# Value pages of a paged cache are requested by ScalarE instead of SyncE

## The chip, the cores and the metric

The kernel runs on one core of a Trainium2 chip. A core has TensorE (PE: matmuls, and weight loads PEld), VectorE (DVE), ScalarE (ACT), GpSimd (POOL) and SyncE (SP, which only requests transfers here), each working through its own list of instructions in order. They meet in semaphores: a wait holds its engine, and all that stands behind it in that engine's list, until a count is reached. The metric is the device time of one launch in microseconds (us). The time before is 1519.34 us, the median of three runs (1517.31 to 1521.70).

## The reference

One transformer step runs over a prompt of 1024 rows and, with the same weights, over 8 sample rows that attend to a paged cache of 4096 past positions. Cut to what matters:

```python
def fox_sample(q, k_new, v_new, logf_new, cache_k, cache_v, cache_logf, page_table):
    k_past = cache_k[page_table].reshape(DB, P, N_HEADS, HEAD_DIM)   # 8 samples x 32 pages of 128 rows
    v_past = cache_v[page_table].reshape(DB, P, N_HEADS, HEAD_DIM)
    ...                                                              # append the new k, v; cumulate log f
    s = jnp.einsum('bqhd,bkhd->bhqk', q, k_all) * HEAD_DIM ** -0.5
    s = s + (Fh[..., P:, None] - Fh[..., None, :])
    p = jax.nn.softmax(s, axis=-1)
    out = jnp.einsum('bhqk,bkhd->bqhd', p, v_all)

def finish(x, attn, pool, w_o, ln1_g, ln1_b, w_gate, w_up, w_down, ln2_g, ln2_b):
    mix = jnp.einsum('bsc,cd->bsd', jnp.concatenate([attn, pool], axis=-1), w_o)
    x1 = layer_norm(DEEPNORM_ALPHA * x + mix, ln1_g, ln1_b)
    hid = jax.nn.silu(x1 @ w_gate) * (x1 @ w_up)                     # 2816 hidden columns
    return layer_norm(DEEPNORM_ALPHA * x1 + hid @ w_down, ln2_g, ln2_b)
```

## The kernel before, in words

The kernel first does the prompt's projections and attention, then its output product, and then, from about 564 us to 1400 us, its feed-forward stage. In this last stage the attention of the 8 samples over the cache is woven in between the matmuls of the feed-forward products. The rest, to 1520 us, is the samples' own feed-forward part, which streams its weights.

**Units and segments.** The order of the stage is written out in units `u`, from 0 to 527. A unit is six matmuls of 512 columns on PE. Hidden columns come in 22 tiles `f` of 128. Segment `G f` (8 units) makes the gate product of a tile, `U f` (8 units) its up product, and `D j` (16 units) adds the down product of tiles 2j and 2j+1. The order is G0 U0 G1 U1 G2 D0, then U2 G3 U3 G4 D1, and so on. Every weight tile arrives raw in `WR`, ACT casts it to a high part (`tile_hi`, L899), POOL subtracts to get the low part (`rest`, L688), and only then may PE use it. After G f, ACT applies silu (`silu`, L931). After U f, DVE multiplies gate and up (L1774), ACT casts the product (`hidden_hi`, L935), and DVE subtracts for the low part (`hidden_lo`, L1778).

**Samples.** Sample `b` owns the 62 units from 62b on, and `o` is the unit within it. Eight chunks of 4 value pages are used in pairs by PE at o = 9, 24, 39 and 54 (`values`, L1301; L1299 adds the new position). Meanwhile POOL multiplies the key pages of the next sample by its query (L681), and DVE sums them (L1600). At o = 1 to 8 the softmax is formed: maximum (PE L1286, DVE L1740 to L1743), exponential (ACT L939, L940), sums (DVE L1748, L1750), denominator (PE L1290). At o = 57 DVE scales the finished sample (`own_heads`, L1761), and PE turns it into columns at o = 59 (`to_columns`, L1309).

**Orders within a visit.** Each engine's list is made by one loop over the units. For ACT a unit holds, in this order: silu, tile_hi, hidden_hi, the exponentials. For DVE: gate times up, hidden_lo, additions of the down product, the samples' work.

**Requests.** SP requests all weight tiles, key pages and value pages. The key and value pages are in two rings of two buffers (`KR`, `VR`). `pages` first reads four page numbers from SBUF into registers (`value_load`, L436), then waits until the ring's buffer is free, then issues four transfers of 256 KB (L441). For values the wait is `v_used`, which PE raises after each chunk. Two chunks are requested together, two units behind their use: o = 11, 26, 41, 56. The first two chunks of the first sample are requested before the loop, at L537 and L538.

Of the kernel before, what the change touches and what calls it, by code (L numbers as in the profile page):

```python
# [37 lines left out]
NB = 8  # L38
H = 8
HD = 64  # L40
AW = H * HD
# [5 lines left out]
CH = 4  # L47
NCH = NPAGE // CH
POOL_PAGES = 320
# [76 lines left out]
VLOAD = tuple(o + 2 for o in VALUES)  # L126
# [67 lines left out]
def build(nc, t):  # L194
    ctx = ExitStack()
    with ctx:
        def sb(name, shape, dt=F32):
            return ctx.enter_context(nc.sbuf_tensor(name, shape, dt))

        def sem(name):  # L200
            return ctx.enter_context(nc.semaphore(name))
# [42 lines left out]
        page = sb("page_sb", [1, NB * NPAGE], I32)  # L244
# [105 lines left out]
        VR = [AR[:, n * 2 * D:(n + 1) * 2 * D] for n in (2, 3)]  # L350
# [66 lines left out]
        v_ld = [sem("v_ld0"), sem("v_ld1")]  # L417
        k_mul, k_red, v_used, bank6_zero = sem("k_mul"), sem("k_red"), sem("v_used"), sem("bank6_zero")
# [14 lines left out]
        def _(sp):  # L433
            def pages(n, ring, slot, cache, done, used=None, count=None):

                numbers = [sp.value_load(page[0:1, bass.ds(n * CH + j, 1)], min_val=0, max_val=POOL_PAGES - 1)  # L436
                           for j in range(CH)]
                if used is not None:
                    sp.wait_ge(used, count)
                for j, p in enumerate(numbers):  # L440
                    sp.dma_start(ring[slot][:, j * AW:(j + 1) * AW],  # L441
                                 cache[bass.ds(p, 1), :, :].rearrange("a p n -> (a p) n")).then_inc(done[slot], 16)
# [54 lines left out]
            def weight_tile(e):  # L497
                kind, f, _ = WORDER[e]
                if e >= WS:
                    sp.wait_ge(ffn_lo, e - WS + 1)  # L500
                sp.dma_start(WR[:, raw_weight(e), :], weight_source(kind, f)).then_inc(ffn_ld[raw_weight(e)], 16)
# [47 lines left out]
            def stream_tile(n):  # L549
                if n < 2:  # L550
                    sp.wait_ge(k_red, NB * NCH)
                elif n < TS:
                    sp.wait_ge(v_used, NB * NCH - 1)
                else:
                    sp.wait_ge(t_used, n - TS + 1)
                sp.dma_start(TR[n % TS], t["ws"][n]).then_inc(t_ld[n % TS], 16)

            for u in range(LAST):
                b, o = divmod(u, WIN)
                for e in range(WS, len(WORDER)):  # L560
                    if WORDER[e - WS][2] + 3 == u:
                        weight_tile(e)
                if u == (NB - 2) * WIN + KRED[-1] + 2:
                    stream_tile(0)
                    stream_tile(1)
                if u == (NB - 1) * WIN + VLOAD[-1]:
                    stream_tile(2)
                    sp.wait_ge(v_used, NB * NCH)
                    sp.dma_start(xs1, t["xs"]).then_inc(e_ld, 16)
                if u == MIX + 1:  # L570
                    sp.wait_ge(ffn_lo, len(WORDER))
                    sp.dma_start(sg, t["ln1_g"].to_broadcast([NB, D])).then_inc(e_ld, 16)
                    sp.wait_ge(am_full, NB)
                    sp.dma_start(sbeta, t["ln1_b"].to_broadcast([NB, D])).then_inc(e_ld, 16)
                for n in range(TS, len(STREAM)):
                    if SUNIT[STREAM[n - TS]] + 1 == u:
                        stream_tile(n)
                if u == TURN1 - 1:
                    sp.dma_start(LG2, t["ln2_g"].to_broadcast([P, D])).then_inc(ln2_ld, 16)
                    sp.dma_start(LB2, t["ln2_b"].to_broadcast([P, D])).then_inc(ln2_ld, 16)  # L580
                if u == TSTART:
                    sp.wait_ge(e_x1, 1)
                    for dst, src in ((sg, t["ln2_g"]), (sbeta, t["ln2_b"])):
                        sp.dma_start(dst, src.to_broadcast([NB, D])).then_inc(e_vec_ld, 16)
                if b >= NB:
                    continue
                for c in range(NCH):
                    n = (b + 1) * NCH + c
                    if o == KLOAD[c] and b + 1 < NB:
                        pages(n, KR, n % 2, t["cache_k"], k_ld, k_red, n - 1)  # L590
                for c in range(2, NCH + 2):
                    n = b * NCH + c
                    if o == VLOAD[c // 2 - 1] and n < NB * NCH:
                        pages(n, VR, n % 2, t["cache_v"], v_ld, v_used, n - 1)
                if o == Q_LOAD and b + 2 < NB:
                    sp.wait_ge(k_mul, (b + 2) * NCH)
                    sp.dma_start(QB[:], q_d[b + 2:b + 3, :].to_broadcast([P, AW])).then_inc(qb_ld, 16)
                if o == G_LOAD and b + 2 < NB:
                    sp.wait_ge(m_max, b + 2)
                    sp.dma_start(GB[:].rearrange("p t h -> p (t h)"), G_d[b + 2]).then_inc(gb_ld, 16)  # L600
# [117 lines left out]
        def _(act):  # L718
# [186 lines left out]
            def rows_hi(v):  # L905
                act.wait_ge(tb_full, T["x1", v] + 1)
                act.copy(XH[:, :, v * P:(v + 1) * P], TB.rearrange("p (k n) -> p k n", k=KC)).then_inc(x1_hi, 1)

            def rows_alpha(v):
                act.wait_ge(x1_hi, v + 1)  # L910
                act.mul(ACC[:, v, :], ACC[:, v, :], ALPHA).then_inc(n1_alpha, 1)
# [16 lines left out]
            def silu(f):  # L928
                act.wait_ge(g_full, f + 1)
                act.wait_ge(hl_done, f)  # L930
                act.activation(GU, PSM[:, 0:2, :].rearrange("p a n -> p (a n)"), ACT.Silu).then_inc(silu_done, 1)  # L931

            def hidden_hi(f):
                act.wait_ge(gu_done, f + 1)
                act.copy(R2[:, 2 * (f % 2), :], GU).then_inc(hh_done, 1)  # L935

            def exponentials(b):
                act.wait_ge(m_sub, b * 2 + 2)
                act.activation(PR[:], PR[:], ACT.Exp).then_inc(m_exp, 1)  # L939
                act.activation(PN[0:NB, :], lsub[:], ACT.Exp).then_inc(m_exp, 1)  # L940

            def normalize(i):
                if i < RT:
                    act.wait_ge(n2_var, i + 1)
                    act.activation(sd[:, i, 0:1], sd[:, i, 1:2], ACT.Sqrt).then_inc(n2_sd, 1)
                if i >= 1:
                    v = i - 1
                    act.wait_ge(n2_rs, v + 1)
                    act.activation(ACC[:, v, :], ACC[:, v, :], ACT.Identity, scale=rs[:, v, 0:1],
                                   bias=rs[:, v, 1:2]).then_inc(n2_y, 1)  # L950

            def sample_root(n):
                act.wait_ge(e_var, n)
                act.activation(sd[0:NB, RT, 0:1], sd[0:NB, RT, 1:2], ACT.Sqrt).then_inc(e_sd, 1)
# [20 lines left out]
            for u in range(LAST):  # L975
                b, o = divmod(u, WIN)
                if u > 0 and u in TURN_U:
                    rows_hi(TURN_U[u])
                if u in (1, 5, 9):
                    rows_alpha(TURN_U[u - 1])  # L980
                for f in range(FT):
                    if END["G", f] == u:
                        silu(f)
                for e in range(2, len(WORDER)):
                    if WORDER[e][2] == u:
                        tile_hi(e)
                for f in range(FT):
                    if END["U", f] + 1 == u:
                        hidden_hi(f)
                if o == EXPONENT and b < NB:  # L990
                    exponentials(b)
                if u >= NORM2 and u % 2 == 0 and (u - NORM2) // 2 <= RT:
                    normalize((u - NORM2) // 2)
                if u == SQRT1:
                    sample_root(1)
                for g in range(TGROUPS):
                    if SUNIT["G", g, 0 if 4 * g + 4 > FT else 1] + 1 == u:
                        sample_gate(g)
                    if SUNIT["S", g, 0] + 1 == u:
                        sample_silu(g)  # L1000
# [1005 lines left out]
```

## Time and profile before

| | |
|---|---|
| median of three runs | 1519.34 us |
| the profiled execution, its own time | 1522.9 us |
| its span, from first to last instruction | 1520.7 us |
| PE busy over the span | 91% |
| DVE, POOL, ACT busy | 48%, 35%, 23% |
| mean granted clock of PE | 0.947 of full speed |
| transfers, mean over the span | 166 GB/s |
| chain that ended last, by engine | PE 78%, DVE 10%, DMA 5%, issue 3%, ACT 2% |

A span is one execution seen by the hardware profiler. The chain that ended last is followed back from the last instruction: at each step to what released it. The share of an engine in the chain is therefore the time in which it set the pace, and a busy share alone is not.

### The profile page before, as it was taken

Reading aid. Unit: us, or ns where it says so; the run is one execution under the profiler, and the core shown is the slowest. Engines: PE = TensorE matmul, PEld = TensorE weight load, DVE = VectorE, ACT = ScalarE, POOL = GpSimd, SP = SyncE. Lnnn points to the kernel's source line nnn. Section 1 sums busy time; section 2 is a strip of 40 time slices with the busy share of each in tenths; the row PEclk is TensorE's granted clock in tenths of the full one; section 3 lists DMA queues with packets and bytes.
Section 4 is the critical chain, followed back from the end, with each engine's and each line's share of the span. In section 5 each row is a group of like instructions: output and inputs, shape, how many; then the busy total and the mean of one; then the engine's idle time right before and its main releaser. Section 6 shows DMA issues by size and latency. Waiting matters only on the chain.

```text
span 1520.7 us, 21098 instructions
## 1 busy us (share of the span) xinstructions
PE 1384.2 (91%) x7585; PEld 1097.4 (72%) x7585; DVE 737.0 (48%) x1014; ACT 354.6 (23%) x514; POOL 534.7 (35%) x203
## 2 busy tenths in 40 slices
PE   7999999999984879999999999999899999998774
PEld 5898989988884867767767677777677777756422
DVE  4745354444659653545354745553554442225702
ACT  3534343533400232021211111212111112112300
POOL 1110000022134327456467365664564652120500
PEclk9999999999997989999999999999999999999756
DMA  7312011010553337666766577666575763424895
GB/s 248 108 56 70 28 57 41 29 49 1 169 191 105 128 116 231 228 199 192 242 191 222 171 246 229 198 225 218 175 230 190 243 248 112 152 106 147 302 347 211
DMA packets 103175, 252.90 MB, mean 166 GB/s; under 512 B 12576, under 2 KB 13985, under 8 KB 97688
## 3 DMA queue, kind: packets, MB, share of 16 engines
q1 hardware_dynamic: 99776, 240.68, 47.7%
q0 software_dynamic: 3296, 10.88, 2.1%
q8 instruction: 60, 0.98, 0.3%
q14 instruction: 43, 0.35, 0.1%
HBM read 241.89 MB, written 9.86 MB: 166 GB/s over the span
## 4 chain that ended last, share of the span: by engine, by line
PE 78%; DVE 10%; DMA 5%; issue 3%; ACT 2%; POOL 1%; SPq 0%; DVEq 0%; ACTq 0%; POOLq 0%
PE PSM L1261 30%; PE PSM L1279 15%; PE PSM L1031 11%; PE PSM L1301 4%; PE PSM L1097 4%; DMA AR<-ws 4%; PE PSM L1044 3%; PE PSM L1083 2%; PE PSM L1207 2%; PE PSM L1350 1%; PE PSM L1363 1%; DVE SC L1600 1%; PE PSM L1240 1%; DMA WR<-xT 1%; PE PSM L1378 1%
## 5 line engine op out<-in xcount | busy, mean ns | idle before, releaser
L681 POOL TENSOR_TENSOR AR<-AR,QB 128x2048 f32<-128x2048 f32 x64 | 300.2, 4699 | 121.7 <-DMA AR<-cache_k 109.1
L688 POOL TENSOR_TENSOR WL<-WR,WH 128x1024 fp32r<-128x1024 f32 x55 | 136.0, 2473 | 336.7 <-ACT WH L899 336.7
L1261 PE MATMUL PSM<-XH,WH 128*128 128x512 f32 x672 | 216.6, 404 | 0.0
L1261 PE MATMUL PSM<-XL,WH 128*128 128x512 f32 x672 | 212.8, 398 | 0.0
L1261 PE MATMUL PSM<-XH,WL 128*128 128x512 f32 x672 | 212.6, 398 | 0.0
L1600 DVE TENSOR_REDUCE SC<-AR 128x32 f32<-128x2048 f32 x64 | 145.8, 2279 | 109.8 <-POOL AR L681 109.8
L1787 DVE TENSOR_TENSOR ACC<-ACC,PSM 128x512 f32<-128x512 f32 x176 | 118.3, 683 | 133.6 <-PE PSM L1279 133.4
L1261 PEld LDWEIGHTS PSM<-XH,WH 128*128 128x128 f32 x672 | 123.4, 189 | 48.8 <-issue 22.2
L899 ACT CAST WH<-WR 128x1024 fp32r<-128x1024 f32 x55 | 57.5, 1047 | 413.6 <-PE PSM L1261 212.0
L1279 PE MATMUL PSM<-R 128*128 128x512 f32 x528 | 150.4, 393 | 0.0
L1261 PEld LDWEIGHTS PSM<-XH,WL 128*128 128x128 f32 x672 | 127.6, 190 | 30.4
L1261 PEld LDWEIGHTS PSM<-XL,WH 128*128 128x128 f32 x672 | 127.4, 190 | 30.2
L1279 PE MATMUL PSM<-WH,R 128*128 128x512 f32 x352 | 141.2, 401 | 4.4 <-DVE R L1778 3.8
L1031 PE MATMUL PSM<-XH,WH 128*128 128x344 f32 x384 | 135.0, 352 | 0.0
L1031 PE MATMUL PSM<-XL,WH 128*128 128x344 f32 x384 | 124.4, 324 | 0.0
L1031 PE MATMUL PSM<-XH,WL 128*128 128x344 f32 x384 | 124.4, 324 | 0.0
L1279 PEld LDWEIGHTS PSM<-R 128*128 128x128 f32 x528 | 99.9, 189 | 21.6
L1774 DVE TENSOR_TENSOR AR<-AR,PSM 128x1024 f32<-128x1024 f32 x22 | 26.8, 1220 | 138.5 <-PE PSM L1261 126.7
L1279 PEld LDWEIGHTS PSM<-WH,R 128*128 128x128 f32 x352 | 66.6, 189 | 32.8 <-DVE ACC L1787 9.7
L839 ACT ACTIVATE AR<-AR,negm 128x128 f32<-128x128 f32 (+3 forms) x64 | 49.7, 776 | 163.2 <-DVE negm L1525 163.2
L1567 DVE TENSOR_SCALAR AR<-PSM,rinv 128x64 f32<-128x64 f32 x64 | 18.1, 283 | 134.6 <-PE PSM L1097 134.6
L1031 PEld LDWEIGHTS PSM<-XH,WH 128*128 128x128 f32 x384 | 74.3, 193 | 2.1 <-issue 1.0
(245 smaller groups left out, 2143.2 us busy)
## 6 DMA issues: line engine op xcount, KB each, us to landing
AR<-cache_k SPq DMA_DIRECT2D x256, 256.0 KB, 3.4
AR<-cache_v SPq DMA_DIRECT2D x256, 256.0 KB, 3.4
AR<-ws SPq DMA_DIRECT2D x37, 1024.0 KB, 7.1
WR<-ffn SPq DMA_DIRECT2D x66, 512.0 KB, 4.3
WR<-w_in SPq DMA_DIRECT2D x16, 512.0 KB, 3.7
WR<-w_o SPq DMA_DIRECT2D x5, 1024.0 KB, 5.1
WR<-xT SPq DMA_DIRECT2D x8, 512.0 KB, 5.6
AR<-negF_d SPq DMA_DIRECT2D x8, 512.0 KB, 3.8
```

The lines of the kernel that those rows point to most:

```text
L681: pool.tensor_tensor(keys, keys, QB[:].rearrange("p (o n) -> p o n", o=1).to_broadcast([P, CH, AW]), ALU.mult).then_inc(k_mul, 1)
L688: pool.tensor_tensor(lo, WR[:, raw_weight(e), :], hi.bitcast(F32), ALU.subtract).then_inc(ffn_lo, 1)
L839: act.activation(L[x % 2][:, 0:w], L[x % 2][:, 0:w], ACT.Exp, scale=-1.0, bias=negm[:, x % 2:x % 2 + 1], accum_out=rsum[:, x % 2:x % 2 + 1 ...
L899: act.copy(weight_slot(kind, f)[0], WR[:, raw_weight(e), :]).then_inc(ffn_hi, 1)
L1031: ins = pe.matmul(third(n, m), w[a][:, tile_slot(n), k * P:(k + 1) * P], x[b][:, k, m * TH:(m + 1) * TH], start=(k == 0 and (a, b) == PART ...
L1044: ins = pe.transpose(TB[:, i * P:(i + 1) * P], src(i), ident[:])
L1097: ins = pe.matmul(ob[:, 0:HD], PT[v % 2][:, kt * P:(kt + 1) * P], VN[p % 2][:, kt * P + hh * HD:kt * P + hh * HD + HD], start=(kt == 0), s ...
L1261: ins = pe.matmul(out[:, hc], (hi, lo)[a][:, k * P:(k + 1) * P], x[b][:, k, hc], start=(k == 0 and n == 0), stop=(k == KC - 1 and n == 2))
L1279: ins = pe.matmul(PSM[:, 2 + n % 4, :], R2[:, 2 * r + a, i * P:(i + 1) * P], w[b][:, half * HALF:(half + 1) * HALF], start=(r == 0 and m = ...
L1301: ins = pe.matmul(PSM[32 * j:32 * j + H, 6, :], PR[:, c * CH + j, :], VR[c % 2][:, j * AW:(j + 1) * AW], start=(c == 0), stop=last, skip_g ...
L1600: dve.tensor_reduce(SC[:, c * CH:(c + 1) * CH, :].rearrange("p j h -> p (j h)"), KR[c % 2].rearrange("p (a n) -> p a n", n=HD), AX.X, ALU. ...
L1787: dve.tensor_tensor(cols, cols, PSM[:, 2 + n % 4, :], ALU.add).then_inc(d_free, 1)
```

## The change

The loop of SP no longer holds the value pages. A function `value_pages` on ACT does the same, with the same page numbers, the same waits, the same buffers and the same units. In ACT's list a visit stands last in its unit (before the norms of the end). Key pages and weights stay on SP.

```diff
@@ SyncE, in the loop over units @@
-                for c in range(2, NCH + 2):
-                    n = b * NCH + c
-                    if o == VLOAD[c // 2 - 1] and n < NB * NCH:
-                        pages(n, VR, n % 2, t["cache_v"], v_ld, v_used, n - 1)
@@ ScalarE @@
+            def value_pages(n):
+
+                numbers = [act.value_load(page[0:1, bass.ds(n * CH + j, 1)], min_val=0, max_val=POOL_PAGES - 1)
+                           for j in range(CH)]
+                act.wait_ge(v_used, n - 1)
+                for j, p in enumerate(numbers):
+                    act.dma_start(VR[n % 2][:, j * AW:(j + 1) * AW],
+                                  t["cache_v"][bass.ds(p, 1), :, :].rearrange("a p n -> (a p) n")).then_inc(v_ld[n % 2], 16)
@@ ScalarE, in the loop over units, behind exponentials(b) @@
+                for c in range(2, NCH + 2):
+                    n = b * NCH + c
+                    if b < NB and o == VLOAD[c // 2 - 1] and n < NB * NCH:
+                        value_pages(n)
```

There are 62 chunks in 31 visits of two, so 248 page numbers and 248 transfers go from SP's list to ACT's. Two places in ACT's list matter below. The line numbers of the changed kernel are 4 lower here than those of the same code before.

The first place is the list of ACT ahead of the first silu (unit 12). `XH` and `ACC` are the last prompt rows of the norm, the table load and ACTIVATE are the silu of tile 0, and the casts are of weight tiles, G1 first. Before:

```order
L907 CAST XH<-PSM 128x8x128
L911 ACTIVATE ACC<-ACC 128x1024
L931 ACT_TABLE_LOAD
L931 ACTIVATE AR<-PSM 128x1024
L899 CAST WH<-WR 128x1024 x3
```

Now, at the same place of ACT's list, the end of the visit of unit 11 stands ahead of the silu:

```order
L944 DMA AR<-cache_v 128x512
L944 ISA
L944 DMA AR<-cache_v 128x512
L927 ACT_TABLE_LOAD
L927 ACTIVATE AR<-PSM 128x1024
L895 CAST WH<-WR 128x1024 x3
```

The first visit of 32 rows (8 page numbers, 8 transfers) came in between the norm's last rows and the silu with its table load.

The second place is the list of ACT at the end of segment U12 (units 304 and 305). `WH<-WR` and `R<-WR` are the casts of weight tiles U13 and D13, `R<-AR` is `hidden_hi` of tile 12, the ACTIVATE ahead is silu 12 and the one behind is silu 13. Before:

```order
L931 ACTIVATE AR<-PSM 128x1024
L899 CAST WH<-WR 128x1024 x3
L899 CAST R<-WR 128x1024
L935 CAST R<-AR 128x1024
L931 ACTIVATE AR<-PSM 128x1024
L899 CAST WH<-WR 128x1024
```

Now the same place reads, at its beginning (the casts of WH are two here, since the visit of unit 289 stands behind the first of the three):

```order
L895 CAST WH<-WR 128x1024 x2
L895 CAST R<-WR 128x1024
L940 TENSOR_LOAD page_sb
L940 ISA x2
L940 TENSOR_LOAD page_sb
```

Behind the two casts the visit begins. It ends 32 rows later, still on ACT, and only then comes `hidden_hi`:

```order
L944 ISA
L944 DMA AR<-cache_v 128x512
L944 ISA
L944 DMA AR<-cache_v 128x512
L931 CAST R<-AR 128x1024
L927 ACTIVATE AR<-PSM 128x1024
```

The visit of unit 304 came between the casts of the weight tiles U13 and D13 and the cast `hidden_hi` of tile 12. It is the only visit that stands between a segment's end and its `hidden_hi`.

## Rows read from the trace of the kernel before

**Rows 1.** Busy time in the stretch 579 to 1360 us (columns: us, engines, PEclk, DMA, GB/s)

```profile
579.00:1360.00 781.00, 764.93 (x3548) 567.58 (x3546) 362.64 (x359) 126.20 (x132) 413.53 (x117) 0.99 0.62 201
```

**Rows 2.** Waits of PE and PEld, 580 to 1360 us: total, times, longest

```profile
PE PSM L1290 <- DVE PND L1750: 13.9, 4, 5.3
PE PSM L1309 <- DVE AR L1761: 1.3, 1, 1.3
...
PEld PSM L1299 <- DMA AR<-cache_v: 0.8, 1, 0.8
```

**Rows 3.** Value-page transfers on SP, all of them: ns min/median/max

```profile
L441 SPq DMA_DIRECT2D AR<-cache_v x256: 332/333/1161, 499.2 to 1327.6; - x128
```

**Rows 4.** Page-number reads on SP, all of them: ns min/median/max

```profile
L436 SPq TENSOR_LOAD <-page_sb x512: 260/266/483, 395.8 to 1325.4; - x171
L436 SPq FUSED_REGOPS  x512: 147/147/177, 396.3 to 1325.7; - x171
```

**Rows 5.** Timeline of SP, 1036 to 1047 us: start, us, what

```profile
1036.56 0.33 SPq L597 DMA_DIRECT2D QB<-q_d  x1
1039.30 7.34 SPq L441 DMA_DIRECT2D AR<-cache_v  x8
```

**Rows 6.** Timeline of ACT, 1042 to 1046 us

```profile
1042.45 1.06 ACT L899 CAST WH<-WR 128x1024 fp32r<-128x1024 f32 x1 [12.95 <-PE PSM L1261]
1043.41 1.04 ACT L899 CAST R<-WR 128x1024 fp32r<-128x1024 f32 x1
1044.36 1.04 ACT L935 CAST R<-AR 128x1024 fp32r<-128x1024 f32 x1
```

**Rows 7.** Timeline of DVE, 1045 to 1048 us

```profile
1045.43 1.64 DVE L1778 TENSOR_TENSOR R<-AR,R 128x1024 fp32r<-128x1024 f32 x1 [1.75 <-ACT R L935]
1046.99 0.74 DVE L1761 SCALAR_TENSOR_TENSOR AR<-PSM,rden,blkmask_sb 128x512 f32<-128x512 f32 x1
```

**Rows 8.** Timeline of PE at the columns of sample 4

```profile
1047.79 1.05 PE L1309 MATMUL PSM<-ones,AR 128*128 128x1 f32 x8 [1.27 <-DVE AR L1761]
```

**Rows 9.** End of an idle time of PE; stretches behind two such, with PEclk

```profile
563.72 0.79 PE L1240 MATMUL PSM<-XH,WH 128*128 128x512 f32 x1 [7.68 <-DVE XL L1639]
...
563.70:569.00 5.30, 5.28 (x22) 2.20 (x22) 2.32 (x2) 0.00 (x0) 1.43 (x1) 0.60 0.65 199
1047.80:1051.20 3.40, 3.40 (x16) 2.67 (x16) 0.17 (x1) 0.00 (x0) 1.48 (x1) 0.70 1.01 334
```

**Rows 10.** Timelines of SP, ACT, POOL and PE around unit 12

```profile
568.47 6.16 SPq L441 DMA_DIRECT2D AR<-cache_v  x8
...
558.20 1.28 ACT L931 ACT_TABLE_LOAD   x1
573.53 1.03 ACT L931 ACTIVATE AR<-PSM 128x1024 f32<-128x1024 f32 x1 [14.05 <-PE PSM L1240]
574.45 1.98 ACT L899 CAST WH<-WR 128x1024 fp32r<-128x1024 f32 x2
...
575.57 4.77 POOL L688 TENSOR_TENSOR WL<-WR,WH 128x1024 fp32r<-128x1024 f32 x2 [10.44 <-ACT WH L899]
...
578.91 0.63 PE L1261 MATMUL PSM<-XH,WH 128*128 128x512 f32 x2
```

**Rows 11.** Timeline of ACT, 673 to 685 us

```profile
673.90 1.04 ACT L899 CAST WH<-WR 128x1024 fp32r<-128x1024 f32 x1
684.18 1.06 ACT L899 CAST WH<-WR 128x1024 fp32r<-128x1024 f32 x1 [9.24 <-PE PSM L1261]
```

**Rows 12.** Timelines of POOL and DVE at the start of sample 5

```profile
1062.58 9.06 POOL L681 TENSOR_TENSOR AR<-AR,QB 128x2048 f32<-128x2048 f32 x2
...
1062.73 4.50 DVE L1750 COPY PD<-psum_row 128x32 f32<-128x32 f32 x1
1067.14 4.54 DVE L1750 COPY PND<-PN 8x32 f32<-8x32 f32 x1
```

**Rows 13.** Transfers issued by POOL at L635: ns min/median/max

```profile
L635 POOL DMA_DIRECT2D k_p<-AR x4: 885/895/927, 62.2 to 275.7; - x4
```

## The prediction, made before the changed kernel was run

> **What bounds the kernel now.** I read the page first, and in it the chain that ended last: 78% of it is PE, and the transfers in it are mostly the weight stream of the samples at the end, which the change does not touch. The pages of cached values are requested and used between 564 and about 1340 us, so I then asked for the busy time of that stretch. From 579 to 1360 us PE is busy for 764.93 of 781 us, and ACT for 126.20 [rows 1]. The list of waits of the same stretch says for what PE waits: 13.9 us for the sums of the softmax, 1.3 us for DVE at the columns, and 0.8 us in a single wait for value pages [rows 2]. So value pages arrive in time now, and the time that SP spends on them is on nobody's path. What can be gained is small, and the question is whether ACT, which feeds PE through weight casts, silu and hidden_hi, can carry the visits without being late.
>
> **The price of a visit.** The trace has no page request on ACT, so the price comes from SP. A transfer takes 0.333 us there [rows 3]. A page number takes 0.266 us to read and 0.147 us for the address [rows 4]. Four of them end to end are seen once between two requests: the query's transfer ends at 1036.56 + 0.33 = 1036.89 us and the value pages start at 1039.30, which leaves 2.4 us [rows 5]. From its first transfer to its last a visit of eight takes 6.16 us, with the second group of numbers inside [rows 10]. So a visit costs 6.2 us where its first four numbers are read during the wait for PE, and 2.4 + 6.2 = 8.6 us where the ring is already free. As bounds I take nothing at all (ACT's own work not being held) below, and above the transfer that POOL issues, 0.895 us [rows 13], so 8 x (0.895 - 0.333) = 4.5 us more a visit. I take SP's price, since it is the same operation with the same operands.
>
> The Trainium skill (DMA: Bandwidth & Descriptors, section Latency and other measured facts) gives the read of a number into a register a floor of about 600 ns. SP's own record of that instruction is 266 ns [rows 4], so the measurement decides for SP. If the page's figure held on ACT, an estimate by it would make each number 0.33 us dearer: 1.3 us for the four that place one below still pays, 2.7 us for the eight of place two, and a sum of 15.4 us instead of 11.4.
>
> **What is removed.** SP loses 31 visits. Nobody on PE's path waited for what stood behind them in SP's list: behind a visit stand key pages, which wait for DVE's sums of the ring's last use, and weight tiles, which wait for POOL's subtraction. So I cost their earlier issue at nothing. What covers it is the work of PE itself [rows 1]. One wait goes: the 0.8 us for value pages [rows 2], since there SP asked for key pages first. That is -0.8 us.
>
> The Trainium skill (DMA: Bandwidth & Descriptors, section Issuing engines are not separate DMA queues) says that transfers from several engines share the same 16 DMA engines, so that a second issuing engine saves only the time of issuing. That speaks against this change: by it the transfers would land no sooner, and the gain would end at the -0.8 us above.
>
> **What is added on ACT.** I laid all 31 visits against ACT's own records of the old trace. A visit can start when its engine's list has reached it and PE has used the old chunk. Then I asked what ACT has next. In most visits ACT is idle for longer than the visit takes. A typical tight one starts behind the cast of 673.90 us, which ends at 674.94; with 8.6 us it is over at 683.5, and the next cast runs at 684.18 [rows 11]. Five or six visits reach 0.2 to 1.5 us into ACT's next piece (casts of tiles D4, G7, U15, the silus 6 and 14), but the weight tile in question is used 8 to 40 units later, a unit being 1.4 us, so these cost nothing. If that cover were gone they would cost what they overlap. Two places remain.
>
> **Place one, unit 12.** The visit of unit 11 can issue when SP does now, at 568.47 us, and ends at 574.63 [rows 10]. Silu 0 ran at 573.53. Its table load ran long ahead, at 558.20, but stands behind the visit in the new list (first order pieces above). So silu 0 can start at 574.63 + 1.28 = 575.91 instead of 573.53, 2.4 us later. Behind it stand the cast of weight tile G1 (0.9 us later) and POOL's subtraction, which started at 575.57 and takes 4.77 / 2 = 2.4 us for the first of its two tiles. It ended at 577.96, and PE began G1 at 578.91 [rows 10]. Now it ends at 580.4. PE is late by 1.5 us.
>
> **Place two, units 304 to 307.** This one carries most of the sum. At the end of segment U12 ACT casts two weight tiles (1042.45 and 1043.41) and then does hidden_hi at 1044.36, when DVE's product had been ready for a while [rows 6]. DVE's subtraction follows at 1045.43, and behind it in DVE's list the scaling of sample 4 at 1046.99 [rows 7]. PE waits for that one at unit 307: its columns start at 1047.79, after an idle time of 1.27 us [rows 8]. There is no slack left in this chain. In the new list the visit of unit 304 stands right between the casts and hidden_hi (second order pieces). The ring is free by then, so the whole 8.6 us falls in. hidden_hi starts at about 1053.0, DVE's scaling at 1055.6, the columns at 1056.4. PE is late by 8.6 us. Queued behind the waiting columns on PE is the whole product of tile 13, so nothing hides it. POOL and DVE get no chance to catch up on something that PE wants later either, as PE's next waits come from the same chain.
>
> **The clock behind an idle time.** After 7.68 us of idle PE was granted 0.60 of full speed for 5.30 us, between its two levels of 1.2 and 2.4 GHz, which loses 0.40 x 5.30 = 2.1 us. After 1.27 us of idle it was 0.70 for 3.40 us, a loss of 1.0 us [rows 8, 9]. Place one gets a new idle time of 1.5 us: +1.0. Place two lengthens one of 1.27 us to 9.9 us: 2.1 instead of 1.0, +1.1.
>
> **The sum.** -0.8 + 1.5 + 1.0 + 8.6 + 1.1 = +11.4 us. The profiled execution took 1522.9 us, 2.2 more than its span and 3.6 more than the median of the runs. Its successor should take 1534.3 us; the median 1519.3 + 11.4 = 1530.7 us. With nothing held on ACT the sum is -0.8, so 1518.5 us. With POOL's price both places grow by 4.5 us: 1539.7 us.
>
> **The rivals.**
> *ACT's requests are nearly free (no change).* If ACT's list passes a visit in little time, both places vanish and 1518.5 us is left. For it: SP is an engine with nothing else to do, and no record tells that ACT works alike. Against it: the page numbers must be in registers before a transfer can be issued, and the list is worked through in order, so at the least the reads stand. For the median to stay within 0.3% (4.6 us), a visit would have to be under about 4 us.
> *The softmax sums come free (faster).* At the start of sample 5 POOL's multiplications run from 1062.58 for 9.06 us, and DVE's two copies of 32 columns take 4.50 and 4.54 us beside them, where such a copy's size asks for a fraction [rows 12]. PE waits 5.3 us for the second [rows 2]. They missed a free stretch by 0.15 us (1062.73 against 1062.58). If the shifted requests let DVE come ahead of POOL here, the 5.3 us go, and with them a loss of clock between the 1.0 and 2.1 us of [rows 9], say 1.7, and the same may happen at the three other such waits, 13.9 us in all [rows 2]. With the requests nearly free, this gives 1519.3 - 0.8 - 7.0 = 1511.5 us; it decides from a shift of 0.2 us on. Against it: POOL's multiplication stands behind a weight tile that comes from the same ACT cast as the exponentials, so both shift together, and ACT has no visit between them. With the two places as priced, even this ends at 1523.7 us.
> *ACT's requests cost like POOL's (slower still).* 1539.7 us as above. At this price several visits of [rows 11] overlap their next piece by 4 us, still inside the cover of 8 units and more. For it speaks only that no row excludes it. Transfers on SP took up to 1.161 us where others were in flight [rows 3], and two requesters now meet more often.
> *The change doesn't do what it says.* The order of the lists shows all 248 transfers on ACT, so this is left out.
>
> **How the numbers follow.** Forecast 0.62, nearly free 0.17, faster 0.09, slower still 0.12. The predicted median is 1530.7 us. The range runs from 1518.5 us, the sum without ACT's price, to 1539.7 us; below it lies mostly the faster case, above it a tail of the last. 0.3% (4.6 us) is about what can be told from no change here. Of the forecast 0.60 is slower by more than that and 0.02 within; the last case is slower; of the nearly free case 0.14 is no change, 0.02 slower and 0.01 faster; of the faster case 0.08 is faster, 0.01 no change. Sums: faster 0.09, same 0.17, slower 0.74.
>
> **What would show it.** Right: ACT has transfer records of about 0.33 us from about 568 us on; in the profile after, hidden_hi of tile 12 starts about 9 us behind the cast of D13's end, and PE's wait for DVE at the columns (L1309 before) is about 10 us instead of 1.3; a wait of about 1.5 us at the first unit of G1; the other waits of PE as before. Wrong: a visit on ACT far from 6.2 or 8.6 us; a PE wait for value pages; the waits for the softmax sums changed by more than 3 us in all; or a place beside these two where PE waits for casts.

## The result, and the profile of the changed kernel

The changed kernel takes 1525.33 us (median of 20 runs, 1519.53 to 1529.46), the kernel before 1519.08 us beside it (20 runs, 1512.88 to 1525.37). The ratio is 1.0036 with a 95% interval of 1.0023 to 1.0049, so the change costs 3.5 to 7.4 us, 6.25 us by the medians. The sign is the forecast one, but the size is about half of the 11.4 us. The question of this part is where the other 5 us are.

The head of the page of the changed kernel: its span, the busy time of each engine, the chain that ended last by engine, and the row of the value transfers (KB each, median us from issue to landing).

```profile
span 1523.7 us, 21100 instructions
PE 1383.3 (91%) x7585; PEld 1097.8 (72%) x7585; DVE 732.2 (48%) x1014; ACT 354.7 (23%) x514; POOL 531.8 (35%) x203
...
PE 74%; DVE 11%; DMA 7%; issue 3%; ACT 2%; POOL 1%; ACTq 1%; SPq 0%; DVEq 0%; POOLq 0%
...
AR<-cache_v ACTq DMA_DIRECT2D x248, 256.0 KB, 4.4
```

The same row of the page of before:

```profile
AR<-cache_v SPq DMA_DIRECT2D x256, 256.0 KB, 3.4
```

The engines' shares are as before. Requested by ACT, a transfer lands 4.4 us after its issue instead of 3.4, so none is quicker by itself. ACTq, the sequencer of ACT, is new in the chain with 1%. The busy times of the stretch of [rows 1] in the changed kernel:

```profile
579.00:1360.00 781.00, 760.56 (x3517) 567.17 (x3516) 354.71 (x358) 124.44 (x131) 407.49 (x116) 0.98 0.59 200
```

PE is busy for 4.4 us less in the same 781 us. Now the price of a request, in the lines grouped by operation (ns min/median/max, first and last start):

```profile
L944 ACTq DMA_DIRECT2D AR<-cache_v x248: 339/340/1319, 565.0 to 1325.9; - x124
...
L940 ACTq TENSOR_LOAD <-page_sb x248: 271/277/476, 553.6 to 1323.7; - x124
```

A transfer takes 0.340 us on ACT and a page number 0.277 us, against 0.333 and 0.266 on SP [rows 3, 4]. SP's price was a good choice. The waits of PE from 570 to 1370 us (total, times, longest):

```profile
PE PSM L1299 <- DVE PND L1759: 12.5, 4, 5.3
PE PSM L1318 <- DVE AR L1770: 7.6, 1, 7.6
...
PE PSM L1270 <- POOL WL L684: 1.4, 1, 1.4
```

They answer to [rows 2]. The wait at the columns of unit 307 grew from 1.3 to 7.6 us and one for POOL at the first unit of G1 is new with 1.4 us: both forecast places are there. The waits for the softmax sums are 12.5 instead of 13.9 us.

**Place one** in the timeline of the changed kernel, ACT first, then POOL and PE (start us, busy us, engine, line, operation, and the idle time before it):

```profile
564.99 6.03 ACTq L944 DMA_DIRECT2D AR<-cache_v  x8
...
572.40 1.03 ACT L927 ACTIVATE AR<-PSM 128x1024 f32<-128x1024 f32 x1
...
574.43 4.74 POOL L684 TENSOR_TENSOR WL<-WR,WH 128x1024 fp32r<-128x1024 f32 x2 [12.87 <-ACT WH L895]
...
576.97 0.70 PE L1270 MATMUL PSM<-XH,WH 128*128 128x512 f32 x2 [1.36 <-POOL WL L684]
```

The visit ends at 571.02, 1.28 us of table load follow, and silu 0 starts at 572.40. PE waits 1.36 us for POOL, where 1.5 was forecast. **Place two**, ACT, then DVE, then PE:

```profile
1037.60 1.04 ACT L895 CAST R<-WR 128x1024 fp32r<-128x1024 f32 x1
1039.00 6.23 ACTq L944 DMA_DIRECT2D AR<-cache_v  x8
1045.27 1.04 ACT L931 CAST R<-AR 128x1024 fp32r<-128x1024 f32 x1 [6.63 <-issue]
...
1047.49 0.74 DVE L1770 SCALAR_TENSOR_TENSOR AR<-PSM,rden,blkmask_sb 128x512 f32<-128x512 f32 x1
...
1048.29 1.87 PE L1318 MATMUL PSM<-ones,AR 128*128 128x1 f32 x8 [7.58 <-DVE AR L1770]
```

The chain of waits runs through the sequencer of ACT in the same place:

```profile
1036.64 0.04 ACT WH L895
...
1036.73 0.28 ACTq L940
...
1037.81 0.27 ACTq L940
```

This is the forecast chain, link by link, but 2 us shorter. The first four page numbers are read from 1036.73 on, while ACT's engine is still at its casts: the last cast runs until 1038.64, and the first transfer goes out at 1039.00. So hidden_hi comes 6.63 us behind the cast, not 8.6. Next the clock (last stretch columns: PEclk, DMA share, GB/s):

```profile
1048.20:1053.20 5.00, 4.91 (x16) 4.12 (x17) 0.23 (x3) 0.00 (x0) 0.00 (x0) 0.50 1.05 396
1053.20:1058.40 5.20, 5.20 (x18) 3.79 (x17) 0.48 (x2) 0.00 (x0) 0.00 (x0) 0.78 0.43 159
```

As long a stretch behind the start of the same columns, in the kernel before:

```profile
1047.80:1058.00 10.20, 10.20 (x42) 7.91 (x43) 1.32 (x6) 0.00 (x0) 1.48 (x1) 0.83 0.79 270
```

Behind 7.58 us of idle PE was granted 0.50 of full speed for 5.0 us, its lower level of 1.2 GHz, and 0.78 for 5.2 us more. That loses 2.5 + 1.1 = 3.6 us. The kernel before lost 0.17 x 10.2 = 1.7 us in as long a stretch; the second stretch of [rows 9] ended at 1051.20 and saw only 1.0 of it. So these two profiles differ by 1.9 us, where the forecast had 1.1. Other profiles follow below.

**The two profiles against each other.** To find what was gained, I matched PE's matmuls by their number in PE's list, and took the time between the same two matmuls in both profiles (changed minus before). Of what comes behind 564 us, +1.5 us lie at G1, and +8.4 at place two and behind it. At the softmax sums of sample 3 the changed kernel gains 3.2 us. Smaller steps elsewhere need other profiles to tell cause from chance, and so does this one.

### The profile page after: what moved, and what is told of

Read it like the earlier page. It is cut to its first block, busy times and chain, and to the rows that moved or that the text cites. A ratio compares the mean times of both kernels' runs of the same rounds, so it can differ in the third digit from the quotient of the medians.

```text
span 1523.7 us, 21100 instructions
## 1 busy us (share of the span) xinstructions
PE 1383.3 (91%) x7585; PEld 1097.8 (72%) x7585; DVE 732.2 (48%) x1014; ACT 354.7 (23%) x514; POOL 531.8 (35%) x203
## 3 DMA queue, kind: packets, MB, share of 16 engines
q10 hardware_dynamic: 35712, 65.03, 12.5%
## 4 chain that ended last, share of the span: by engine, by line
PE 74%; DVE 11%; DMA 7%; issue 3%; ACT 2%; POOL 1%; ACTq 1%; SPq 0%; DVEq 0%; POOLq 0%
PE PSM L1270 30%; PE PSM L1288 15%; PE PSM L1040 9%; PE PSM L1310 4%; PE PSM L1106 4%; DMA AR<-ws 4%; PE PSM L1053 3%; PE PSM L1092 2%; PE PSM L1216 1%; PE PSM L1359 1%; DMA WR<-xT 1%; PE PSM L1372 1%; DVE SC L1609 1%; DMA WR<-w_o 1%; DVE ACC L1635 1%
## 5 line engine op out<-in xcount | busy, mean ns | idle before, releaser
L895 ACT CAST WH<-WR 128x1024 fp32r<-128x1024 f32 x55 | 57.5, 1047 | 410.4 <-PE PSM L1270 198.9
```

The lines of the kernel that those rows point to most:

```text
L895: act.copy(weight_slot(kind, f)[0], WR[:, raw_weight(e), :]).then_inc(ffn_hi, 1)
```

## Experiments

All edits are to the kernel before, or to the changed kernel where said. Each was timed in five rounds beside the kernel before; a ratio is against that. For every one I also took the time between the same matmuls of PE, as above.

### Place two alone, and the visit behind hidden_hi

The first moves only the visit of unit 304 to ACT. `value_pages` is the function of the change.

```diff
-                    if o == VLOAD[c // 2 - 1] and n < NB * NCH:
+                    if o == VLOAD[c // 2 - 1] and n < NB * NCH and n not in (40, 41):
@@ ScalarE, behind exponentials(b) @@
+                if u == 4 * WIN + VLOAD[-1]:
+                    value_pages(40)
+                    value_pages(41)
```

> The kernel before, with one visit of the 31 on ScalarE: that of unit 304 (chunks 40 and 41); SyncE keeps the other 30. The theory of one place says that this visit alone makes the columns of sample 4 late: between the end of segment U12 and the columns there are 5.4 us before and 11.7 us in the changed kernel, and the slow clock behind costs 1.8 us more, so this kernel should be 8.1 us slower than before (ratio 1.0053). The rival, that the loss is spread over all visits (two queues of transfers that disturb each other, ScalarE's list growing by a thousand rows), says less than 1 us here.

Measured: 1530.21 against 1521.13 us, ratio 1.0059 (1.0038 to 1.0080), +9.0 us by the medians (5.8 to 12.2). By the medians, one visit of 31 costs more than the whole change. Its timeline on ACT and PE's wait:

```profile
1042.82 6.28 ACTq L948 DMA_DIRECT2D AR<-cache_v  x8
1049.14 1.04 ACT L935 CAST R<-AR 128x1024 fp32r<-128x1024 f32 x1 [6.91 <-issue]
...
PE PSM L1321 <- DVE AR L1773: 7.9, 1, 7.9
```

The second takes the changed kernel and moves the same visit one unit later, where it stands behind hidden_hi.

```diff
-                    if b < NB and o == VLOAD[c // 2 - 1] and n < NB * NCH:
+                    late = int(n in (40, 41))
+                    if b < NB and o == VLOAD[c // 2 - 1] + late and n < NB * NCH:
```

> The changed kernel, with the visit of unit 304 one unit later on ScalarE, so behind hidden_hi of tile 12 instead of ahead of it. The theory of one place says that 6.3 + 1.8 = 8.1 us come back, which puts it 1.8 us below the kernel before (ratio about 0.999, with PE's wait for DVE at the columns back at 1.3 us). The rival of a spread loss says that it stays near the changed kernel's 1.0036 to 1.0041.

Measured: 1514.86 us, ratio 0.9960 (0.9937 to 0.9983). PE's waits in it:

```profile
PE PSM L1319 <- DVE AR L1771: 1.3, 1, 1.3
...
PE PSM L1271 <- POOL WL L684: 1.4, 1, 1.4
```

The wait at the columns is back at the 1.3 us of [rows 2]. Between the same matmuls, the step that ends at the columns (1039.29 to 1047.79 us before) is 6.3 to 6.6 us longer in the three kernels that have the visit there: the changed one, this section's first, and the one of the next section that leaves it in place. In the ten other profiles, before's two among them, it is 0.0, with one of 0.3.

The clock behind it is less regular. From the columns on, the same matmuls up to 1062.11 us took 1.8, 1.9 and 0.7 us more than in the first profile of before in these three kernels. In the others the differences are 1.5 us less in three (the control below is one), nothing in five, and 1.6 us more in the kernel with the visits of units 180 and 227, told last in the section on the gain. The control had the same idle time of 1.3 us ahead of the columns as before and was granted 1.00 for the 10.2 us behind it, where before was granted 0.83. So what an idle time costs in clock differs from one execution to the next. The means are +1.5 us with the visit and -0.3 without it.

Place two is then worth about 6.5 + 1.8 = 8.3 us, and the time of the first kernel holds this. The forecast had 9.7. The place was right, and only 1.4 of the missing 5 us are there. What is more, the kernel without it is faster than before (0.9960, where I had expected 0.999), and the forecast had no term for that.

### Place one

Both visits one unit later, the edit above with `n in (2, 3, 40, 41)`, and then the same kernel measured once more:

> The changed kernel, with two visits one unit later on ScalarE: that of unit 304 behind hidden_hi, that of unit 11 behind silu 0 and the cast of weight tile G1. The theory of two places and a gain elsewhere (SyncE, rid of value pages, requests key pages sooner, so that GpSimd's multiplication no longer holds up VectorE's softmax copies of sample 3) says: 8.1 + 1.5 us less than the changed kernel, 3.3 us below the kernel before (ratio 0.9978). If that gain of the profile was chance, it is as fast as the kernel before less the 0.8 us of the value-page wait (0.9995). A spread loss says 1.003.

Measured: 1511.96 us, ratio 0.9945 (0.9921 to 0.9969).

> The changed kernel with the visits of units 11 and 304 one unit later, again. The terms read from the profiles (value-page wait -1.3, sample 3's sums -3.1, sample 6's sums +1.2) give -3.2 us against before (ratio 0.9979); the first measurement gave 0.9945 with an interval that ends at 0.9969. If the terms are complete, this one comes out between 0.996 and 0.999; if a gain is missing from them, it stays at 0.9945.

Measured: 1513.90 against 1519.08 us, ratio 0.9957 (0.9934 to 0.9979). Both came out faster than the 0.9978 and the 0.996 to 0.999 that I had expected from the terms read so far.

Then only the first visit, with `n in (2, 3)`:

> The changed kernel with the visit of unit 11 one unit later, behind silu 0 and the cast of weight tile G1; the visit of unit 304 stays where the change put it. The wait of 1.4 us at the first unit of G1 should go, and with it the 1.2 us more at the sums of sample 1 in the two profiles that have it: 2.7 us less than the changed kernel's 1.0036, so 1.0018. The wait at the columns of sample 4 should stay at 7.6 us. If place one costs nothing in the end, the ratio stays at 1.0036.

Measured: 1520.35 against 1521.09 us, ratio 1.0007 (0.9977 to 1.0037). Its wait for POOL at G1 is gone; the one for DVE at the columns is 7.7 us.

Between the same matmuls, +1.5 us lie at G1's start in the two kernels with the early visit and none in those with the late one. Behind it the forecast had put 1.0 us of clock. The stretch to the sums of sample 1 was 1.22 and 1.24 us longer in the two with the place, but also 0.85 longer in this one with the visit late (nothing in the two profiles with both late), and 4.5 longer in a kernel that has no such visit at all (the last one of the next section); there, a long wait of PE for softmax sums fell at sample 1. So this loss is not tied to the place. Place one is worth 1.5 us, and no loss of clock could be told from chance.

### Where the gain is: visits taken off SP

First a control: the kernel before under a new name, to see how much two profiles of one kernel differ.

> The kernel before, unchanged, measured against itself as a control of the method and for a second profile. Ratio 1.000, within the interval. Its profile shows which differences are chance: up to unit 8 of the feed-forward stage all kernels run the same lists, and the changed kernel's profile was 3.6 us ahead there; if that was a lucky or unlucky clock, the second profile of before will differ from the first by 2 to 6 us there as well, among others at 396 to 402 us, where the first ran at a lower clock.

Measured: 1520.72 against 1519.08 us, ratio 1.0010 (0.9990 to 1.0031). The times agree, but its profile has a span of 1512.5 us against 1520.7, 8.2 us shorter. Of these, 7.6 us lie ahead of 564 us, where all kernels run the same lists. The largest piece is a stretch of 25 matmuls that took 8.9 us in the first profile, at a granted clock of 0.62, and 6.1 us in the control, at 1.00. First the profile of before, then the control:

```profile
393.60:402.60 9.00, 7.58 (x28) 4.81 (x27) 4.76 (x9) 3.56 (x6) 0.00 (x0) 0.62 0.64 210
...
389.40:395.60 6.20, 4.47 (x28) 3.06 (x27) 4.79 (x9) 3.56 (x6) 0.00 (x0) 1.00 0.63 193
```

The span of a single profile is therefore no witness for 5 us; a difference counts when it stands at the same matmuls in several kernels.

Two such places were left. The first is the sums of sample 3, ahead of which the visit of unit 180 stands. Before, the timelines of SP, POOL and DVE read:

```profile
843.22 6.88 SPq L441 DMA_DIRECT2D AR<-cache_v  x8
...
852.98 1.88 SPq L441 DMA_DIRECT2D AR<-cache_k  x4
...
858.67 4.65 POOL L681 TENSOR_TENSOR AR<-AR,QB 128x2048 f32<-128x2048 f32 x1 [2.41 <-DMA AR<-cache_k]
...
859.14 4.46 DVE L1741 TENSOR_TENSOR PR<-SC,Mb 128x256 f32<-128x256 f32 x1
...
866.06 3.24 DVE L1750 COPY PD<-psum_row 128x32 f32<-128x32 f32 x1
```

and in the changed kernel:

```profile
845.28 2.00 SPq L441 DMA_DIRECT2D AR<-cache_k  x4
...
853.66 4.61 POOL L677 TENSOR_TENSOR AR<-AR,QB 128x2048 f32<-128x2048 f32 x1
...
856.59 1.96 DVE L1750 TENSOR_TENSOR PR<-SC,Mb 128x256 f32<-128x256 f32 x1
...
861.14 0.18 DVE L1759 COPY PD<-psum_row 128x32 f32<-128x32 f32 x1
```

Before, the key pages stood behind the value visit in SP's list and came at 852.98. POOL waited 2.41 us for them and began to multiply just as DVE formed the softmax, so DVE's subtraction took 4.46 us and its copy 3.24. Without the visit SP asks for them 7.7 us earlier on the profile's clock, of which 2.6 us are PE's own lead at this place in this profile, so 5.1 us earlier against PE. POOL's multiplication ends 1.7 us after DVE's subtraction begins, and the same two instructions take 1.96 and 0.18 us. In both kernels the subtraction ends 0.28 us after the multiplication beside it (863.60 and 863.32, 858.55 and 858.27); with no multiplication beside it, at sample 5 of the kernel before (1056.77), the same instruction took 0.42 us. To test this by itself, only the visit of unit 180 goes to ACT (the first edit, with chunks 24 and 25 and `2 * WIN`):

> The kernel before, with one visit of the 31 on ScalarE: that of unit 180 (chunks 24 and 25). Behind it SyncE has key pages for sample 4, requested at 852.98 and 859.02 us before; without the visit they should go about 6 to 9 us earlier, GpSimd's multiplication should be over before VectorE subtracts the maximum of sample 3 and copies its sums, and PE's wait for the sums of sample 3 (2.1 us) should go, with clock 3.1 us in all: ratio 0.9980. If the earlier requests gain nothing, as the prediction had it, the ratio is 1.000 within 1 us.

Measured: 1516.32 against 1521.13 us, ratio 0.9975 (0.9951 to 1.0000), -4.8 us by the medians. In it the same copy and PE's waits for sums read:

```profile
856.18 0.18 DVE L1762 COPY PD<-psum_row 128x32 f32<-128x32 f32 x1
...
PE PSM L1302 <- DVE PND L1762: 11.5, 3, 5.3
```

The matmuls with sample 3's sums (856.99 to 869.90 us before) take 3.2 us less in all seven profiles of kernels with this visit on ACT. In the four profiles with it on SP they take 0.0 to 0.2 us more than in the first profile of before. (The two kernels that make POOL wait, below, are counted in neither.) So the gain is 3.2 us. Two of these four also lose 1.6 us of clock right behind it, and none of the seven does, so it may be up to 1 us more on average.

The second place is the value step of unit 240, ahead of which the visit of unit 227 stands. In the control, SP (first two rows) and PE:

```profile
920.87 1.88 SPq L441 DMA_DIRECT2D AR<-cache_k  x4
925.15 6.17 SPq L441 DMA_DIRECT2D AR<-cache_v  x8
...
931.62 1.04 PE L1301 MATMUL PSM<-AR,PR 128*8 128x512 f32 x8
935.64 1.02 PE L1299 MATMUL PSM<-AR,PN 128*8 128x512 f32 x1 [2.97 <-DMA AR<-cache_v]
```

and in the changed kernel, ACT and PE:

```profile
913.73 6.01 ACTq L944 DMA_DIRECT2D AR<-cache_v  x8
...
934.11 1.05 PE L1310 MATMUL PSM<-AR,PR 128*8 128x512 f32 x8
```

SP asks for the pages 6.5 us ahead of the step (925.15 and 931.62), behind key pages that wait for their ring, and PE waits 2.97 us for the second chunk. ACT asks 20.4 us ahead (913.73 and 934.11). The delay at this step varies from one profile to the next. Over its length in the changed kernel it is 0.0 and 4.5 us in the two profiles of before, and 1.3 and 1.5 us in the kernels with only the visit of unit 304 and only that of unit 180 on ACT. It is nothing in all that have the visit of unit 227 on ACT. The mean of the four is 1.8 us; the 2.3 of the expectations below (and their 3.1 for the first place) was my first reading, and it counted with them the kernel that makes POOL wait (4.5), where key pages and so value pages are late by that edit. The 0.8 us of [rows 2] is this same step in the first profile of before: it was a wait of the weight loads (PEld), and PE's matmuls lost nothing by it. Only that visit on ACT (chunks 30 and 31, `3 * WIN + VLOAD[2]`), and both of them:

> The kernel before, with one visit of the 31 on ScalarE: that of unit 227 (chunks 30 and 31). On SyncE it stands behind a key chunk that waits for VectorE, and in five profiles with this visit on SyncE the value step of unit 240 took 0.0, 4.5, 1.3, 1.5 and 4.5 us more than in the five profiles with it on ScalarE, where it never waits: mean 2.3 us. So the median should fall by 2.3 us, ratio 0.9985, and the step should take 3.3 us as in all profiles with the visit on ScalarE. If the waits were only seen under the profiler, or come back elsewhere, the ratio is 1.000.

Measured: 1519.47 against 1521.09 us, ratio 0.9988 (0.9958 to 1.0018). By itself this does not tell a gain of 2.3 us from none.

> The kernel before, with two visits on ScalarE, those of units 180 and 227. If these two are all that the change gains, the sum is 3.1 + 2.3 = 5.4 us: ratio 0.9964, the same within 2 us as the changed kernel with both late visits put behind (0.9945 and 0.9957). If the other 27 visits gain as well, this kernel stays 2 us or more above those.

Measured: 1515.31 us, ratio 0.9964 (0.9937 to 0.9990). That is 5.5 us of gain (1.5 to 9.6), where 3.2 + 1.8 = 5.0 is asked for. The interval is too wide to prove the second term by the time; the matched steps carry it. No gain could be tied to any of the other visits.

### The softmax sums on purpose

The rival "the softmax sums come free" hit a mechanism that the previous section found at work. If POOL's multiplication beside them is what makes DVE slow, then POOL should wait until they are copied. The edit to the kernel before, in POOL's loop ahead of the first multiplication of each sample:

```diff
+                    if o == KMUL[0]:
+                        pool.wait_ge(m_sum, b * 2 + 2)
```

> The kernel before, with one wait more: GpSimd starts the first multiplication of each sample only when VectorE has copied the softmax sums of the sample ahead. The theory that VectorE's small copies (4.5 us each beside a multiplication, 0.16 us alone) are held by GpSimd's work says that most of PE's 13.9 us of waits for the sums go, and with the clock behind them 13 to 18 us: ratio 0.988 to 0.992. The rival, that the copies wait for their input or that the wait only moves the lateness to the maximum of the next sample, says 0.998 or more.

Measured: 1502.25 (6 runs) against 1519.08 us, ratio 0.9881 (0.9850 to 0.9911). A copy of sample 5's sums on DVE, and PE's waits from 570 to 1370 us:

```profile
1055.40 0.18 DVE L1752 COPY PD<-psum_row 128x32 f32<-128x32 f32 x1
...
PE PSM L1301 <- DMA AR<-cache_v: 6.4, 2, 3.8
```

The copy takes 0.18 us where it took 4.50 beside POOL [rows 12], and no wait of PE for the sums is left, of 13.9 us. The Trainium skill (SBUF — State Buffer, section Who interferes with whom) says that VectorE in some forms of its copies, and with two inputs in SBUF, beside a GpSimd instruction that reads SBUF, needs a pair of ports that it shares with GpSimd, and that whoever issues first holds it for its whole instruction while the other is blocked. The traces agree, with 0.18 and 4.50 us: the slow copy is as long as one multiplication (4.53 us each). They show the times, not the ports. Now value pages are late, 6.4 us in two waits, since SP asks for key pages ahead of them. So the two edits belong together: both visits behind their units, all value pages on ACT, and POOL's wait.

> The changed kernel with both visits one unit later, and with GpSimd's wait for the softmax sums. Of the gain of the key pages that come sooner (3.1 us at sample 3) nothing should be left to add, since it works through the same hold of VectorE by GpSimd: so the time should be that of the kernel before with GpSimd's wait, less the 1.3 us of the value-page wait, not the sum of both gains. In numbers: ratio 0.987 to 0.991, and within 2 us of e6. If the two gains are of different kinds, it is 3 us or more below e6.

Measured: 1496.97 us (6 runs), ratio 0.9846 (0.9816 to 0.9875), 22 us below the kernel before and the best of all. It is 5.3 us below the one just told, where I expected them within 2 us: I had put the value pages at 1.3 us, and they make PE wait 6.4 us in that kernel. PE's waits show no value page and no softmax sum; one of 3.8 us for the low part of a product (R) has come up:

```profile
PE PSM L1291 <- DVE R L1790: 3.8, 1, 3.8
```

## Why the prediction was right in sign and too large

| step of the prediction | forecast | shown |
|---|---|---|
| a request costs on ACT what it costs on SP | 0.333 us each | 0.340 us |
| place one, PE's wait | +1.5 | +1.5 (wait of 1.36) |
| place one, clock | +1.0 | not told from chance |
| place two, PE's wait | +8.6 | +6.5 |
| place two, clock | +1.1 | +1.8 (0.7 to 1.9 in three profiles, less a mean of -0.3) |
| the wait for value pages | -0.8 | -1.8 (mean of 0.0 to 4.5) |
| key pages and weights asked for earlier | 0 | -3.2 |
| sum | +11.4 | +4.8 (measured 3.5 to 7.4) |

**The step that failed** is "So I cost their earlier issue at nothing". It was argued from PE's waits: none of them named a key page. But the wait of PE for softmax sums is a wait for DVE, DVE is slow while POOL multiplies, and the time at which POOL multiplies is set by the key pages, which stood behind a value visit in SP's list. The wait `POOL <- DMA AR<-cache_k` was to be read one link further. It is worth 3.2 us: all profiles with the visit of unit 180 on ACT have it, also that of the kernel with this visit alone, and none with it on SP has it unless POOL is made to wait.

**The value pages** were the right term, misread and mis-sized: the 0.8 us was a wait of weight loads that cost PE nothing in that profile, and others hold a delay of up to 4.5 us at the same step. Both terms together make 5.0 us, where the kernel with two visits on ACT measured 5.5 (1.5 to 9.6).

**Place two** was found from the order and priced a little high (8.3 against 9.7), with two errors that partly cancel. The visit's first four numbers are read beside the casts, so 2.0 us less of it were seen at hidden_hi (6.63 against 8.6). The clock cost 1.8 us on average where 1.1 was forecast from one row for each case, and it differs between executions by as much. The kernel with that visit alone (+9.0 us, 5.8 to 12.2) carries the sum of the two.

**Place one** was right in its wait; its clock term is not shown.

**The rivals.** Nearly free requests fall with ACT's records and with place two. POOL's price falls with 0.340 us. The faster rival had the right mechanism, softmax sums freed by shifted requests, and the wrong place: I put it at sample 5, and it happened at sample 3. At sample 5 the visit of unit 304 also went out of SP's list, and the changed kernel asks for the key pages from 1045.22 us on, 13.6 us ahead of the copy of that sample's maximum on DVE, where it was 4.5 us before (1052.03). But POOL was not waiting for them. Its multiplication stands behind a weight tile there, as the prediction had said against this rival, and the copy is as slow as ever. POOL, then DVE, in the changed kernel:

```profile
1062.47 2.42 POOL L684 TENSOR_TENSOR WL<-WR,WH 128x1024 fp32r<-128x1024 f32 x1 [19.99 <-ACT WH L895]
1064.85 9.06 POOL L677 TENSOR_TENSOR AR<-AR,QB 128x2048 f32<-128x2048 f32 x2
...
1064.99 4.50 DVE L1759 COPY PD<-psum_row 128x32 f32<-128x32 f32 x1
```

I also let it stand or fall as a whole beside the two places, where it was a term of the sum. The Trainium skill's rule (DMA: Bandwidth & Descriptors, section Issuing engines are not separate DMA queues), that a second issuing engine saves only the time of issuing, would have left -0.8 us of gain. By the rows on landing it is right: a transfer takes no less time, 4.4 against 3.4 us. But about 5 us came from requests that no longer stood behind others, where the rule would have left only the 0.8.

**What stays open.** The two kernels with both visits behind measured 0.9945 and 0.9957, about 7 us of gain, and the two terms above give 5.0. Both intervals hold 5.0, and the changed kernel's own time asks for only 1.5 + 8.3 - 5.5 = 4.3. A third gain of 1 to 2 us is possible and was not found. Some steps differ between profiles of one and the same kernel: at sample 6's sums PE took 1.1 us more in the first profile of the kernel with both visits behind and nothing more in the second. Up to 564 us the profiles differ by up to 8.0 us, the larger pieces where the granted clock differs. Why the clock falls in one execution and not in the next stays open.

## What to carry to other kernels

Splitting a list of requests over two engines is worth what waits inside the one list, and it costs what the visit pushes back in the other: lay each visit against the next piece of work that the critical engine wants, and move it one unit behind where it falls ahead of that. A wait of PE for a slow DVE instruction is to be followed to what makes it slow, here a GpSimd multiplication beside it, and that one to its transfers. A small wait in one profile is a sample: look for it in a second profile of the same kernel before it goes into a sum.

## What the runs showed of the hardware

- ACT's sequencer reads page numbers from SBUF while its engine is still at earlier casts: four reads from 1036.73 us on, beside casts that end at 1038.64. Then eight transfers hold the list for 6.0 to 6.3 us, about the 6.16 us of SP [rows 10].
- A DVE copy of 32 columns takes 0.18 us, and 3.24 to 4.54 us when a GpSimd multiplication of 128x2048 runs; ordering the two by a wait on GpSimd gave 17 us (1502.25 against 1519.08 us).
- Two profiles of one kernel differed by 8.2 us in span, 7.6 of them ahead of the changed part, and 2.8 of these in 25 matmuls at a granted clock of 0.62 in one and 1.00 in the other. The medians of 12 and 23 runs agreed within 0.2%.
- Behind the same idle time of 1.3 us PE was granted 0.83 for 10.2 us in one profile of the kernel before and 1.00 in the other.
